# Low-rank inputs multiplied ahead of the norm, their token shift on GpSimd, and the mixer's norm and shift in two halves

## The chip, the core and the metric

The kernel runs on one NeuronCore of a Trainium2 chip. The metric is the device time of one execution in microseconds (us). Five engines work beside each other and meet through semaphores: TensorE (PE in the profile, with PEld for its weight loads), VectorE (DVE), ScalarE (ACT), GpSimd (POOL) and the queues that issue DMAs, most of them on SyncE (SP).

## The reference, cut to what matters

One inference step of a two-layer decoder, for 256 prompt tokens and 8 sequences of 8 new tokens: 320 columns in all. The change lies in layer 0, between the first feed-forward block and the RWKV-7 mixer:

```python
xn = rms_norm(h, mix_norm)
x_prev = concat([shift_prev, xn[:-1]])             # the token before; per sequence
xs = xn + (x_prev - xn) * mu                       # six mixes of each token with the one before
k = xs[1] @ w_k ; r, v alike
w = -softplus(-(w0 + tanh(xs[3] @ w1) @ w2)) - 0.5 # w1: 1024 x 64, w2: 64 x 1024
a = sigmoid(a0 + (xs[4] @ a1) @ a2)                # a1: 1024 x 64, a2: 64 x 1024
```

## The kernel before, in words

All activations lie transposed: 1024 features as 8 tiles of 128 partitions, 320 tokens in the free dimension. `h` is the residual stream, `xn` the normed input, `df` (buffer `A_(0)`) the difference to the token before. A dense product takes its weights in slabs of 1024 x 256 through four slots. Each slab is loaded, split by ScalarE (`hi`, the rounded copy) and VectorE (`lo`, the rest) into two parts, and multiplied in three passes (`mm3`, lines L722 to L724). The inputs of k, r and v are split in the same way: VectorE mixes (`mixed_raw`), ScalarE makes the high part (`high_inputs`), VectorE the low part (`mixed_low`). Each engine runs its list in program order, so an instruction that waits holds up all behind it on its engine.

Results of TensorE go to 8 banks of PSUM, taken in turn. `plan_tiles` numbers the tiles and says who frees each ("a" ScalarE, "d" VectorE); `begin(t)` waits until tile t - 8 has been freed.

After the feed-forward block the order was this. TensorE sums the squares in columns (L876), turns the old shift rows (`shift_in`, L883) and spreads the root mean square over 128 partitions (`rms_mix0`, L890, L892). VectorE norms eight tiles (L2080, `mixer_norm`) and forms `df` in two halves (L2177 to L2180). Then it goes through `mixed_input("k")` (L2183 for `mixed_raw`, L2034 for `mixed_low`), the low part of slab k.1, the eight mixes of r, and the copies of the first two k tiles (`k_out(0)`, L2204). TensorE meanwhile multiplies the low-rank pair in fp32: `wa1` with `xn` (L900), then `wa1_mu` with `df` (L905), into one tile. Then it takes slab k.0, the 16 tiles of the pair's second product (`wa2`, L917), and slabs k.1 to k.3. ScalarE takes the tanh (L1671) of the first product behind all of `high_inputs("k")` (L1667), and the sigmoids (L1678) of the second. GpSimd scales `wa1` by `mu` to `wa1_mu` (L2801).

```python
mixed_input("k")
lo(first_slab["k"] + 1)
...
for m in range(DT):
    mixed_raw("r", m)
k_out(0)
```

Tile 6 of the 16 tiles of `wa2` uses the bank of the first k tile, which `k_out(0)` frees. The low-rank weights lie in slot 2, so slab k.3 can be loaded into it only when all tiles of `wa2` are done.

Of the kernel before, what the change touches and what calls it, by code (L numbers as in the profile page):

```python
# [7 lines left out]
P = 128  # L8
D = 1024
DT = D // P  # L10
# [29 lines left out]
def plan_tiles():  # L40
# [210 lines left out]
def build(nc, A, O):  # L251
    first, owner = plan_tiles()

    def tl(name, m):

        return first[name] + m if name in first else first[f"{name}.{m // 2}"] + m % 2

# [16 lines left out]
    with ExitStack() as ctx:  # L274
# [63 lines left out]
        shT = sm(DT * BS).rearrange("p (m b) -> p m b", m=DT)  # L338
# [35 lines left out]
        def cols(w, k0, k1, c0, n):  # L374
            return w[k0 * P:k1 * P, c0:c0 + n].rearrange("(k p) m -> p k m", p=P)

# [164 lines left out]
        def _(sp):  # L541
# [58 lines left out]
            def other_consts():  # L600
# [10 lines left out]
                 (tile_done, first["wa2"] + 2 * DT))  # L611
# [94 lines left out]
        def _(pe):  # L706
# [33 lines left out]
            def gemm(name, x_hi, x_lo, ready=None, norm_name=None, parts=range(4)):  # L740

                for q in parts:
                    s = first_slab[name] + q
                    split(s)
                    t = tl(name, 2 * q)
# [3 lines left out]
                    for k, mt in order:  # L749
                        if k == 0:  # L750
                            begin(t + mt)
# [4 lines left out]
                        mm = mm3(bank(t + mt, T), s, k, mt, x_hi[:, k, :], x_lo[:, k, :], k == 0, k == DT - 1)  # L756
# [114 lines left out]
            ffn(0)  # L871
            t = first["norm_mix0"]
# [4 lines left out]
            end(mm)  # L877
            pe.wait_ge(S("consts_in"), 16)
# [6 lines left out]
            end(mm)  # L885
            t = first["rms_mix0"]
# [8 lines left out]
            t = first["wa1"]  # L895
            begin(t)
            pe.wait_ge(S(f"slab{LORA}"), low_rank[1])
# [10 lines left out]
            def mixed_gemm(name, *parts):  # L908
                gemm(name, xs_hi[name], AR_(mix_buf[name]), (S("xs_split"), "krv".index(name) * DT), parts=parts)

            mixed_gemm("k", 0)
            act_done(first["wa1"])
            for m in range(DT):
                for e, pr in enumerate((slice(0, HD), slice(HD, P))):
                    t = first["wa2"] + 2 * m + e
                    begin(t)
                    end(pe.matmul(bank(t, T), wa2[pr, m * P:(m + 1) * P], root[pr, :], start=True, stop=True))  # L917
            mixed_gemm("k", 1, 2, 3)
# [637 lines left out]
        def _(act):  # L1556
            def filled(t):
                act.wait_ge(tile_done, t + 1)
# [21 lines left out]
            def next_input(name, src, m):  # L1580

                act.wait_ge(dve_freed, freed["d"][first[src] + m + 1])
                if name in gain:
                    high(name, m)
                square(name, m)

# [76 lines left out]
            def high_inputs(name):  # L1663

                for m in range(DT):
                    act.wait_ge(S("xs_raw"), mixes.index(name) * DT + m + 1)
                    act.activation(xs_hi[name][:, m, :], A_(mix_buf[name])[:, m, :], ACT.Copy).then_inc(S("xs_hi"), 1)  # L1667

            high_inputs("k")
            filled(first["wa1"])  # L1670
            act.activation(root[0:HD, :], bank(first["wa1"], T, HD), ACT.Tanh)  # L1671
            act.activation(root[HD:P, :], ps[HD:P, first["wa1"] % 8, 0:T], ACT.Copy).then_inc(act_freed, 1)
            hi(first_slab["k"] + 2)
            for m in range(DT):
                for e, (out, bias) in enumerate(((A_(6), "rw_w0"), (A_(7), "rw_a0"))):
                    t = first["wa2"] + 2 * m + e
# [338 lines left out]
        def _(dve):  # L2015
# [55 lines left out]
            def mixer_norm(param):  # L2071
# [848 lines left out]
```

## Time and profile before

| | us |
|---|---|
| median of 3 runs | 1607.17 (1606.51 to 1610.16) |
| span of the profiled execution, first to last instruction | 1605.8 |
| TensorE busy | 1562.1 |
| VectorE busy | 974.1 |
| ScalarE busy | 688.6 |
| GpSimd busy | 94.3 |

The span leaves out what lies around the first and the last instruction. The profiled execution's whole time is not listed; the median is 1.4 us above its span. "Busy" counts the time in which an engine had an instruction in work. An fp32 product stands as two passes per matmul in the profile, and once in the listings of the program.

### The profile page before, as it was taken

What the parts mean: (1) busy time and instruction counts of PE and PEld (TensorE: products, weight loads), DVE (VectorE), ACT (ScalarE), POOL (GpSimd) and SP (SyncE); (2) the same over time, 40 slices, a digit from 0 to 9 for tenths busy, and PEclk for the clock granted to TensorE, in tenths of its full rate; (3) what the DMA queues carried; (4) which work ended last, traced back from release to release, by engine and by line L of the source; (5) the groups of instructions that cost most, each with busy time, mean ns of one, the idle gap of its engine ahead of it and who ended that gap; (6) DMA issues with size and microseconds to landing.
All of it is one profiled execution on the core that took longest, in us unless ns stands there. A gap on an engine that the chain in (4) does not pass through costs nothing.

```text
span 1605.8 us, 34794 instructions
## 1 busy us (share of the span) xinstructions
PE 1562.1 (97%) x14400; PEld 1470.5 (92%) x14400; DVE 974.1 (61%) x1539; ACT 688.6 (43%) x1048; POOL 94.3 (6%) x129
## 2 busy tenths in 40 slices
PE   7999999998999999999999999999999999999997
PEld 7999997997888899999999999999777769999997
DVE  6655436686886575554467655546767766655532
ACT  5443325564656544433343443333445544433321
POOL 0000000002322100000002430000000000000000
PEclk9999999999999999999999999999999999999999
DMA  7444452430100554444545544447689984444441
GB/s 234 157 155 139 141 180 68 153 109 16 30 17 18 165 170 157 145 137 154 163 128 181 164 151 142 144 153 256 232 308 385 387 289 132 140 149 157 142 154 53
DMA packets 207199, 255.02 MB, mean 159 GB/s; under 512 B 17858, under 2 KB 188114, under 8 KB 206946
## 3 DMA queue, kind: packets, MB, share of 16 engines
q1 hardware_dynamic: 203426, 247.64, 46.0%
q0 software_dynamic: 3648, 5.57, 1.4%
q8 instruction: 96, 1.57, 0.4%
q14 instruction: 29, 0.24, 0.0%
HBM read 246.84 MB, written 6.35 MB: 158 GB/s over the span
## 4 chain that ended last, share of the span: by engine, by line
PE 89%; DVE 7%; ACT 2%; issue 1%; DMA 1%; SPq 0%; DVEq 0%
PE ps L722 23%; PE ps L723 23%; PE ps L724 23%; PE ps L1017 4%; PE ps L1012 3%; PE ps L1358 3%; PE ps L1447 2%; PE ps L774 1%; DVE ring_r L2034 1%; DVE arena L2183 1%; PE ps L1442 1%; PE ps L1152 1%; PE ps L1168 1%; PE ps L1043 1%; PE ps L1374 0%
## 5 line engine op out<-in xcount | busy, mean ns | idle before, releaser
L722 PE MATMUL ps<-arena_r,ring_r 128*128 128x320 f32 (+1 forms) x2016 | 625.8, 310 | 0.0
L724 PE MATMUL ps<-arena_r,ring_r 128*128 128x320 f32 (+1 forms) x2016 | 623.3, 309 | 0.0
L2034 DVE TENSOR_TENSOR ring_r<-ring,ring_r 128x2048 fp32r<-128x2048 f32 (+1 forms) x130 | 291.3, 2242 | 254.2 <-ACT ring_r L1564 148.4
L722 PEld LDWEIGHTS ps<-arena_r,ring_r 128*128 128x128 f32 x2016 | 379.8, 188 | 3.9 <-issue 3.0
L724 PEld LDWEIGHTS ps<-arena_r,ring_r 128*128 128x128 f32 x2016 | 379.8, 188 | 0.0
L723 PE MATMUL ps<-arena_r,ring_r 128*128 128x320 f32 x1136 | 351.0, 309 | 0.0
L723 PE MATMUL ps<-xn_r,ring_r 128*128 128x320 f32 (+2 forms) x880 | 272.3, 309 | 0.0
L723 PEld LDWEIGHTS ps<-arena_r,ring_r 128*128 128x128 f32 x1136 | 213.2, 188 | 0.2
L2034 DVE TENSOR_TENSOR arena_r<-arena,arena_r (+3 forms) x155 | 141.5, 923 | 109.8 <-ACT arena_r L1564 49.1
L1564 ACT ACTIVATE ring_r<-ring 128x2048 fp32r<-128x2048 f32 (+1 forms) x70 | 128.3, 1834 | 130.0 <-DMA ring<-in_ffn_w_out 90.3
L722 PE MATMUL ps<-arena_r 128*128 128x320 f32 x592 | 183.2, 309 | 0.0
L724 PE MATMUL ps<-arena_r 128*128 128x320 f32 x592 | 182.9, 309 | 0.0
L723 PEld LDWEIGHTS ps<-xn_r,ring_r 128*128 128x128 f32 x880 | 166.7, 189 | 0.2
L1608 ACT ACTIVATE ring_r<-ring 128x2048 fp32r<-128x2048 f32 x60 | 114.0, 1900 | 8.6 <-DMA out_k_sample<-arena 8.3
L1619 ACT ACTIVATE arena_r<-arena (+1 forms) x80 | 37.1, 472 | 174.9 <-DVE arena L2109 174.9
L722 PEld LDWEIGHTS ps<-arena_r 128*128 128x128 f32 x592 | 111.1, 188 | 0.1
L724 PEld LDWEIGHTS ps<-arena_r 128*128 128x128 f32 x592 | 111.1, 188 | 0.0
L1614 ACT ACTIVATE arena<-arena 128x320 f32<-128x320 f32 x80 | 36.6, 472 | 146.1 <-DVE arena L2098 146.0
L723 PE MATMUL ps<-arena_r 128*128 128x320 f32 x304 | 93.9, 309 | 0.0
L723 PE MATMUL ps<-xn_r,arena_r 128*128 128x320 f32 x288 | 89.0, 309 | 0.0
L1358 PE MATMUL ps<-const,ring 128*128 128x128 f32 x512 | 67.1, 277 | 0.3 <-ACT arena L1915 0.3
L1358 PEld LDWEIGHTS ps<-const,ring 128*128 128x128 f32 x512 | 55.9, 140 | 11.6 <-issue 10.4
(365 smaller groups left out, 1877.9 us busy)
## 6 DMA issues: line engine op xcount, KB each, us to landing
ring<-in_ffn_w_in SPq DMA_DIRECT2D x67, 1024.0 KB, 5.1
arena<-in_cache_v SPq DMA_DIRECT2D x64, 512.0 KB, 6.5
ring<-in_cache_k SPq DMA_DIRECT2D x64, 512.0 KB, 5.6
ring<-in_ffn_w_out SPq DMA_DIRECT2D x24, 1024.0 KB, 5.2
arena<-in_ffn_w_in SPq DMA_DIRECT2D x21, 1024.0 KB, 5.1
ring<-in_rw_w_rkv SPq DMA_DIRECT2D x11, 1024.0 KB, 5.2
ring<-in_ffn_w_out SPq DMA_DIRECT2D x12, 768.0 KB, 4.3
arena<-in_ffn_w_out SPq DMA_DIRECT2D x8, 1024.0 KB, 5.2
```

What stands on the lines that cost most here:

```text
L722: pe.matmul(out, part(s, 1)[:, k, cs], x_hi, start=first_, stop=False)
L723: pe.matmul(out, part(s, 1)[:, k, cs], x_lo, start=False, stop=False)
L724: return pe.matmul(out, part(s, 0)[:, k, cs], x_hi, start=False, stop=last)
L1012: return pe.matmul(out, lhsT, rhs, start=start, stop=stop)
L1017: mm = pe.matmul(out(pr), lhsT(pr), rhs(pr), start=start, stop=stop)
L1358: mm = pe.transpose(ps[:, turn_bank(b, j, half), m * P:(m + 1) * P], k_page(b, j)[:, (4 * half + m) * P:(4 * half + m + 1) * P], ident)
L1447: mm = pe.matmul(ps[32 * g:32 * g + 32, bk, c0:c0 + 256], q_cur[b % 2][:, (2 * g + r) * 32:(2 * g + r + 1) * 32], k_feat[u % 2][:, 2 * g + ...
L1564: act.activation(part(s, 1), raw(s), ACT.Copy).then_inc(S("w_hi"), 1)
L1608: act.activation(part(s0 + j + 2, 1), raw(s0 + j + 2), ACT.Copy).then_inc(S("w_hi"), 1)
L1614: act.activation(sg[:, j + mt, :], sg[:, j + mt, :], ACT.Silu).then_inc(S("silu_ready"), 1)
L1619: act.activation(hid_hi[:, bass.ds(i * 4 + f, 1), :], hid[:, bass.ds(i * 4 + f, 1), :], ACT.Copy).then_inc(S("hid_hi"), 1)
L2034: return TT(out, x, high.bitcast(F32), ALU.subtract)
```

## The change

The first low-rank product no longer waits for the norm. It rests on two facts: the norm multiplies a whole token by one number, and the shift moves whole tokens, so both may be applied to the product's columns instead of its inputs.

- ScalarE writes `raw_in`, `h` times the gain of the norm, tile by tile as the feed-forward block ends. The 8 old shift rows stand behind it as columns 320 to 327.
- TensorE multiplies `wa1` by `raw_in` in pieces between the steps of the norm, and `wa1_mu` by all 328 columns of `raw_in` into a second tile.
- ScalarE copies the spread root mean square (`rs`) and both products (`lora_sum`, `lora_prev`) to SBUF, and loads the table of tanh ahead. GpSimd applies norm and shift to them in six operations. The tanh stands between the fifth and the sixth of ScalarE's high parts of k.
- VectorE norms and shifts tiles 0 to 3, mixes them for k, and only then norms and shifts tiles 4 to 7.
- The 16 tiles of `wa2` are done in two groups of 8: behind slab k.0, and in the middle of slab k.1.

```diff
@@ plan_tiles
-    add("rms_mix0", 1)
-    add("wa1", 1, "a")
+    add("rms_mix0", 1, "a")
+    add("wa1", 2, "a")
     add("k.0", 2)
-    add("wa2", 2 * DT, "a")
-    for q in range(1, 4):
+    add("wa2_0", DT, "a")
+    add("k.1", 1)
+    add("wa2_1", DT, "a")
+    add("k.1b", 1)
+    for q in range(2, 4):
         add(f"k.{q}", 2)
@@ tensor
             ffn(0)
+            def lora_raw(*ks):
+                for k in ks:
+                    pe.wait_ge(S("raw_in"), k + 1)
+                    mm = pe.matmul(bank(lora, T), wa1[:, k, :], raw_in[:, k, 0:T], start=(k == 0), stop=(k == DT - 1))
+                return mm
...
+            lora_raw(0, 1, 2)
             t = first["norm_mix0"]
...
+            lora_raw(3, 4)
             t = first["shift_in"]
...
+            lora_raw(5)
             t = first["rms_mix0"]
...
+            end(lora_raw(6, 7))
+            begin(lora + 1)
+            pe.wait_ge(S("lora_scaled"), 2)
+            dve_done(first["shift_in"])
             for k in range(DT):
-                pe.wait_ge(S("xn_raw"), k + 1)
-                pe.matmul(bank(t, T), wa1[:, k, :], xn[:, k, :], start=(k == 0), stop=False)
-            pe.wait_ge(S("lora_scaled"), 2)
-            for k in range(DT):
-                if k % 4 == 0:
-                    pe.wait_ge(S("df_ready"), k // 4 + 1)
-                mm = pe.matmul(bank(t, T), wa1_mu[:, k, :], A_(0)[:, k, :], start=False, stop=(k == DT - 1))
+                mm = pe.matmul(bank(lora + 1, TX), wa1_mu[:, k, :], raw_in[:, k, :], start=(k == 0), stop=(k == DT - 1))
             end(mm)
...
             mixed_gemm("k", 0)
-            act_done(first["wa1"])
...
-            mixed_gemm("k", 1, 2, 3)
+            lora_out(0)
+            mixed_gemm("k", 1, between=lambda: lora_out(1))
+            mixed_gemm("k", 2, 3)
@@ scalar
+            def raw_input(m):
+                act.activation(raw_in[:, m, 0:T], h[:, m, :], ACT.Copy, scale=prm("mix_norm", m)).then_inc(S("raw_in"), 1)
...
+            filled(first["rms_mix0"])
+            act.wait_ge(S("xn_raw"), 4)
+            act.activation(rs[:, :], bank(first["rms_mix0"], T), ACT.Copy).then_inc(act_freed, 1)
+            filled(lora)
+            act.activation(lora_sum, bank(lora, T), ACT.Copy).then_inc(act_freed, 1)
+            filled(lora + 1)
+            act.activation(lora_prev, bank(lora + 1, TX), ACT.Copy).then_inc(act_freed, 1)
+            act.activation(fstat[:, 0, 0:1], eps, ACT.Tanh)
...
-            high_inputs("k")
-            filled(first["wa1"])
-            act.activation(root[0:HD, :], bank(first["wa1"], T, HD), ACT.Tanh)
-            act.activation(root[HD:P, :], ps[HD:P, first["wa1"] % 8, 0:T], ACT.Copy).then_inc(act_freed, 1)
+            high_inputs("k", range(0, 5))
+            act.wait_ge(S("lora_summed"), 3)
+            act.activation(lora_sum[0:HD, :], lora_sum[0:HD, :], ACT.Tanh).then_inc(S("lora_tanh"), 1)
+            high_inputs("k", range(5, DT))
@@ vector
+            normed(range(0, 4), bank(first["rms_mix0"], T))
+            shifted(slice(0, 4))
+            dve.wait_ge(S("df_ready"), 1)
+            for m in range(4):
+                mixed_raw("k", m)
+                if m >= 2:
+                    mixed_low("k", m - 2)
+            dve.wait_ge(act_freed, freed["a"][first["rms_mix0"] + 1])
+            normed(range(4, DT), rs[:, :])
+            mixed_low("k", 2)
+            mixed_low("k", 3)
+            shifted(slice(4, DT))
             dve.wait_ge(S("df_ready"), 2)
-            mixed_input("k")
+            for m in range(4, DT):
+                mixed_raw("k", m)
+                if m >= 6:
+                    mixed_low("k", m - 2)
+            mixed_low("k", DT - 2)
+            mixed_low("k", DT - 1)
             lo(first_slab["k"] + 1)
@@ gpsimd
+            pool.wait_ge(act_freed, freed["a"][first["wa1"] + 2])
+            pool.tensor_tensor(lora_prev[:, 0:T], lora_prev[:, 0:T], rs[:, :], ALU.mult).then_inc(S("lora_normed"), 1)
+            pool.tensor_tensor(lora_sum, lora_sum, rs[:, :], ALU.mult).then_inc(S("lora_normed"), 1)
+            pool.wait_ge(S("lora_normed"), 2)
+            pool.tensor_tensor(lora_sum, lora_sum, lora_prev[:, 0:T], ALU.subtract).then_inc(S("lora_normed"), 1)
+            pool.wait_ge(S("lora_normed"), 3)
+            for to, x in ((lora_sum[:, 1:TP], lora_prev[:, 0:TP - 1]), (lora_rest[:, :, 1:QS], prev_rest[:, :, 0:QS - 1]),
+                          (lora_rest[:, :, 0], lora_prev[:, T:TX])):
+                pool.tensor_tensor(to, to, x, ALU.add).then_inc(S("lora_summed"), 1)
```

How this moves the instructions is best seen in the built programs (each row is an instruction, with the line of its own kernel; a line number of the changed kernel is some 14 to 80 higher than that of the same code before). On TensorE, behind the last pass of the feed-forward block, there stood:

```order
935 L876 MATMUL ps<-const,root 128x1 x3
936 L883 MATMUL ps<-const,arena 128x8 x8
937 L890 MATMUL ps<-const,small 128x128 x2
938 L892 MATMUL ps<-const,small 128x64
939 L900 MATMUL ps<-xn,ring 128x320 x8
940 L905 MATMUL ps<-arena,ring 128x320 x8
```

and now there stands:

```order
935 L895 MATMUL ps<-arena,ring 128x320 x3
936 L905 MATMUL ps<-const,root 128x1 x3
937 L895 MATMUL ps<-arena,ring 128x320 x2
938 L913 MATMUL ps<-const,arena 128x8 x8
939 L895 MATMUL ps<-arena,ring 128x320
940 L921 MATMUL ps<-const,small 128x128 x2
941 L923 MATMUL ps<-const,small 128x64
942 L895 MATMUL ps<-arena,ring 128x320 x2
943 L931 MATMUL ps<-arena,ring 128x328 x8
```

The eight products with `wa1` now lie around the three small steps of the norm, six of them ahead of the spread root mean square.

On VectorE, from the norm to the first slab split behind it, the changed kernel has (L2131 norms, L2228 to L2231 shift, L2234 mixes, L2083 makes a low part or splits a slab):

```order
96 L2131 SCALAR_TENSOR_TENSOR xn<-h,par,ps 128x320 x4
97 L2228 TENSOR_TENSOR arena<-xn 128x4x255
98 L2229 TENSOR_SCALAR arena<-xn 128x4
99 L2230 TENSOR_TENSOR arena<-xn 128x4x8x7
100 L2231 TENSOR_TENSOR arena<-arena,xn 128x4x8
101 L2234 SCALAR_TENSOR_TENSOR arena<-arena,par,xn 128x320 x3
102 L2083 TENSOR_TENSOR arena_r<-arena,arena_r 128x320
103 L2234 SCALAR_TENSOR_TENSOR arena<-arena,par,xn 128x320
104 L2083 TENSOR_TENSOR arena_r<-arena,arena_r 128x320
105 L2131 SCALAR_TENSOR_TENSOR xn<-h,par,rs 128x320 x4
```

The first low parts (102, 104) moved ahead of the norm of tiles 4 to 7 (105), which together with its shift stood ahead of them before; nothing was added or taken from this stretch.

On ScalarE, behind the split of slab k.1, the changed kernel has (L1716 makes the high parts of k; before, they followed that split directly):

```order
81 L1597 ACTIVATE ring_r<-ring 128x2048
82 L1705 ACTIVATE rs<-ps 128x320
83 L1707 ACTIVATE root<-ps 128x320
84 L1709 ACTIVATE arena<-ps 128x328
85 L1710 ACT_TABLE_LOAD
86 L1710 ACTIVATE fstat<-small 128x1
87 L1716 ACTIVATE arena_r<-arena 128x320 x5
88 L1720 ACTIVATE root<-root 64x320
89 L1716 ACTIVATE arena_r<-arena 128x320 x3
```

Five rows (82 to 86) now stand ahead of the first high part of k.

## Rows read from the trace of the kernel before

**Rows 1.** The page: the span, and the busy time of each engine.

```profile
span 1605.8 us, 34794 instructions
...
PE 1562.1 (97%) x14400; PEld 1470.5 (92%) x14400; DVE 974.1 (61%) x1539; ACT 688.6 (43%) x1048; POOL 94.3 (6%) x129
```

**Rows 2.** Busy time by stretch; the third last number is TensorE's granted clock.

```profile
252.00:258.80 6.80, 6.07 (x23) 4.66 (x24) 3.96 (x10) 2.06 (x2) 0.00 (x0) 0.50 0.33 115
...
280.00:340.00 60.00, 59.93 (x418) 57.51 (x416) 44.34 (x58) 35.51 (x54) 1.23 (x2) 1.00 0.43 142
...
507.00:515.00 8.00, 8.00 (x143) 7.40 (x142) 4.17 (x8) 5.31 (x10) 3.31 (x4) 0.57 0.01 3
```

**Rows 3.** TensorE in order of time: start, us, line, tiles, passes, idle before.

```profile
249.44 0.31 PE L724 MATMUL ps<-arena_r,ring_r 128*128 128x320 f32 x1
251.51 0.97 PE L876 MATMUL ps<-const,root 128*128 128x1 f32 x6 [1.76 <-DVEq L2064]
252.41 1.02 PE L883 MATMUL ps<-const,arena 8*128 8x8 f32 x8
253.36 1.22 PE L890 MATMUL ps<-const,small 128*128 128x128 f32 x4
...
255.94 5.97 PE L900 MATMUL ps<-xn,ring 128*128 128x320 f32 x16 [0.73 <-DVE xn L2080]
261.74 0.43 PE L905 MATMUL ps<-arena,ring 128*128 128x320 f32 x1
...
265.81 0.55 PE L722 MATMUL ps<-arena_r 128*128 128x320 f32 x1
```

**Rows 4.** VectorE in order of time, the same columns.

```profile
255.24 3.76 DVE L2080 SCALAR_TENSOR_TENSOR xn<-h,par,ps 128x320 f32<-128x320 f32 x8 [1.54 <-PE ps L892]
259.15 1.22 DVE L2177 TENSOR_TENSOR arena<-xn 128x1020 f32<-128x1020 f32 x1 [0.15 <-DVE xn L2080]
...
260.79 1.21 DVE L2177 TENSOR_TENSOR arena<-xn 128x1020 f32<-128x1020 f32 x1
...
262.54 1.48 DVE L2183 SCALAR_TENSOR_TENSOR arena<-arena,par,xn 128x320 f32<-128x320 f32 x3
263.93 0.48 DVE L2034 TENSOR_TENSOR arena_r<-arena,arena_r 128x320 fp32r<-128x320 f32 x1
...
269.46 2.28 DVE L2034 TENSOR_TENSOR ring_r<-ring,ring_r 128x2048 fp32r<-128x2048 f32 x1
...
275.58 0.88 DVE L2204 COPY arena<-ps 128x320 f32<-128x320 f32 x2
```

**Rows 5.** TensorE at the outputs of the low-rank pair and the slab after.

```profile
276.11 3.35 PE L917 MATMUL ps<-root,ring 64*128 64x320 f32 x20 [1.05 <-DVE arena L2204]
279.40 0.42 PE L722 MATMUL ps<-arena_r,ring_r 128*128 128x320 f32 x1
```

**Rows 6.** ScalarE in order of time, the same columns.

```profile
263.12 1.39 ACT L1667 ACTIVATE arena_r<-arena 128x320 fp32r<-128x320 f32 x3 [8.54 <-DVE arena L2183]
...
268.86 1.28 ACT L1671 ACT_TABLE_LOAD   x1
270.15 0.43 ACT L1671 ACTIVATE root<-ps 64x320 f32<-64x320 f32 x1
270.60 0.43 ACT L1672 ACTIVATE root<-ps 64x320 f32<-64x320 f32 x1
...
284.63 1.92 ACT L1564 ACTIVATE ring_r<-ring 128x2048 fp32r<-128x2048 f32 x1 [0.52 <-DMA ring<-in_rw_w_rkv]
```

**Rows 7.** GpSimd, and VectorE beside its second row, in order of time.

```profile
237.37 2.04 POOL L2801 TENSOR_TENSOR ring<-ring,par 128x512 f32<-128x512 f32 x2 [236.73 <-DMA ring<-in_rw_a]
...
371.59 3.44 POOL L2827 TENSOR_TENSOR ring<-xn,const 128x512 f32<-128x512 f32 x2 [2.17 <-ACT xn L1774]
...
371.54 0.69 DVE L2366 TENSOR_TENSOR extra<-xn,const 128x512 f32<-128x512 f32 x1 [0.48 <-ACT xn L1774]
372.27 1.64 DVE L2367 TENSOR_TENSOR extra<-extra,const 128x512 f32<-128x512 f32 x1
```

More of the change, by code:

```diff
@@ L375, in cols @@
             return w[k0 * P:k1 * P, c0:c0 + n].rearrange("(k p) m -> p k m", p=P)
+        TX = T + BS
+        raw_in = arena[:, o_v:o_v + DT * TX].rearrange("p (m t) -> p m t", m=DT)
+        shT = raw_in[:, :, T:TX]
+        lora_sum, lora_prev = root, arena[:, o_v + DT * TX:o_v + (DT + 1) * TX]
+        assert o_v + (DT + 1) * TX <= o_xh
         def slot_(slot, r=False):
@@ L738, in norm, with gemm @@
                 end(pe.matmul(bank(t, T), ones, root[:, :], start=True, stop=True))
-            def gemm(name, x_hi, x_lo, ready=None, norm_name=None, parts=range(4)):
+            def gemm(name, x_hi, x_lo, ready=None, norm_name=None, parts=range(4), between=None):
                 for q in parts:
@@ L871, in _ @@
             ffn(0)
+            lora = first["wa1"]
+            def lora_raw(*ks):
[3 more added lines that the diff above has]
+                return mm
+            begin(lora)
+            pe.wait_ge(S(f"slab{LORA}"), low_rank[1])
+            lora_raw(0, 1, 2)
             t = first["norm_mix0"]
@@ L893, in _, with mixed_gemm, lora_out @@
                           start=True, stop=True))
[L895 to L897 removed]
+            end(lora_raw(6, 7))
+            begin(lora + 1)
+            pe.wait_ge(S("lora_scaled"), 2)
+            dve_done(first["shift_in"])
             for k in range(DT):
[L899 to L918 removed]
+                mm = pe.matmul(bank(lora + 1, TX), wa1_mu[:, k, :], raw_in[:, k, :], start=(k == 0), stop=(k == DT - 1))
+            end(mm)
+            def mixed_gemm(name, *parts, between=None):
+                gemm(name, xs_hi[name], AR_(mix_buf[name]), (S("xs_split"), "krv".index(name) * DT), parts=parts,
+                     between=between)
+            def lora_out(half):
+                pe.wait_ge(S("lora_tanh"), 1)
+                for m in range(4 * half, 4 * half + 4):
+                    for e, pr in enumerate((slice(0, HD), slice(HD, P))):
+                        t = lora_tile(m, e)
+                        begin(t)
+                        end(pe.matmul(bank(t, T), wa2[pr, m * P:(m + 1) * P], lora_sum[pr, :], start=True, stop=True))
+            mixed_gemm("k", 0)
+            lora_out(0)
+            mixed_gemm("k", 1, between=lambda: lora_out(1))
+            mixed_gemm("k", 2, 3)
             pe.wait_ge(S("shift_cols"), 1)
@@ L1556, in _ @@
         def _(act):
+            lora = first["wa1"]
             def filled(t):
@@ L1675, in _ @@
                 for e, (out, bias) in enumerate(((A_(6), "rw_w0"), (A_(7), "rw_a0"))):
-                    t = first["wa2"] + 2 * m + e
+                    t = lora_tile(m, e)
                     filled(t)
@@ L2075, in mixer_norm, with normed @@
                 filled(first["shift_in"])
-                free(CP(shT.rearrange("p m b -> p (m b)"), bank(first["shift_in"], DT * BS)))
-                t = first["rms_mix0"]
-                filled(t)
-                for m in range(DT):
-                    ins = STT(xn[:, m, :], h[:, m, :], prm(param, m, 0), bank(t, T), ALU.mult, ALU.mult)
-                    ins.then_inc(S("xn_raw"), 1)
-                dve.wait_ge(S("xn_raw"), DT)
-                dve.sem_inc(dve_freed, 1)
+                free(CP(shT, bank(first["shift_in"], DT * BS).rearrange("p (m b) -> p m b", m=DT)))
+                filled(first["rms_mix0"])
+            def normed(ms, rms):
+                for m in ms:
+                    STT(xn[:, m, :], h[:, m, :], prm("mix_norm", m, 0), rms, ALU.mult, ALU.mult
+                        ).then_inc(S("xn_raw"), 1)
+                dve.wait_ge(S("xn_raw"), ms[-1] + 1)
             def ffn(n):
@@ L2171, in _ @@
             ffn(0)
[L2172 removed]
+            mixer_norm()
             xs_sample = xn[:, :, TP:T].rearrange("p m (b t) -> p m b t", b=BS)
```

43 lines of the change are left out of this document (27 added, 16 removed).

## The prediction

> **What bounds the kernel now.** I read the page first: TensorE is busy for 1562.1 of 1605.8 us [rows 1]. So a change can win only where TensorE stands still or does work that can go, and it loses wherever it makes TensorE stand. The view by stretch shows no room in the k and r slabs (59.93 of 60 us busy) and two kinds of loss elsewhere: stretches at a granted clock of 0.50 [rows 2], which is 1.2 of its two levels of 1.2 and 2.4 GHz, and waits. I then went through the place of the change engine by engine in order of time.
>
> TensorE [rows 3] ends the feed-forward block at 249.44 + 0.15 = 249.59, waits 1.76 us for the sum of squares, does the small steps of the norm from 251.51 to about 255.2, waits 0.73 us, multiplies the low-rank pair from 255.94 to 265.8, and begins slab k.0 at 265.81. Its clock fell at about 252.0, 2.4 us after the block's last pass, and was back at 258.9, 2.9 us after it had taken up products of 320 columns.
>
> VectorE [rows 4] norms from 255.24, shifts from 259.15, and makes the first low part of k at 263.93, so the first tile of k was ready 1.4 us before TensorE came for it. To this point the low-rank pair is the later one. But VectorE then works without a pause to 269.46 (low parts done) and to 275.58, where the first k tile is copied out of its bank. That copy is what ends TensorE's next wait: TensorE has issued k.0 and six of the 16 output tiles of the pair, stands 1.05 us, and goes on at 276.11 with ten more tiles to 279.40, when slab k.1 begins [rows 5]. From there it doesn't stop. So two engines in turn decide this place: TensorE up to 265.8, and **VectorE from 255.24 to 275.6**. The end of the kernel moves with the second, the moment at which the first k bank comes free.
>
> **The change, part by part.** *The head, on TensorE.* A product of 320 columns costs two passes. At full clock the 16 passes of L905 start from 261.74 on, the last just ahead of the slab at 265.81, so 15 steps of 0.27 and 0.54 a product [rows 3]. Three products from 249.59 take 1.6 us and are done at 251.2, ahead of the norm at 251.51: nothing lost. The three that come between the small steps do delay the spread root mean square, by 3 x 0.54 = 1.6 us. Against that the small steps from 252.41 to 255.24 ran at half clock; if the products now keep TensorE at 2.4 GHz they take between half their 2.83 us and all of it. VectorE's norm then begins between 252.4 + 1.4 + 1.6 = 255.4 and 256.9; I take 255.6, since the wait ahead of the fall is gone. It matters little, as the next step shows.
>
> *The second product and ScalarE.* Two more `raw_in` products and 16 passes of 328 columns (0.276 each, 4.4 us) follow from about 255.3. TensorE is through at 255.3 + 1.1 + 4.4 + 0.2 for the tail = 261.0. ScalarE's high parts of k now stand behind it: the copy of `lora_prev` (0.45, as from 270.15 to 270.60), the table of tanh (1.28) and a one-column tanh (I allow 0.1), then 0.47 for the first high part [rows 6]. That is 261.0 + 2.3 = 263.3. VectorE has its first three mixes at 255.6 + 4 x 0.47 + 0.15 + 1.64 + 0.1 + 1.4 = 260.8 [rows 4], and its next instruction is the first low part. So it stands for some 2.5 us, with the norm of tiles 4 to 7 queued behind it. The first low part starts at 263.35, 0.6 ahead of the 263.93 of before.
>
> The row has the table load as 1.28 us with the next activation 0.01 behind it [rows 6]. The Trainium skill ("ScalarE: Activation LUTs", section "What ACT_TABLE_LOAD costs") counts 1283 ns for the load and some 1380 ns for a drain, together 2.66 us a switch. By the page the sum would be 1.4 us higher; the row decides, and shows no drain.
>
> *VectorE behind it.* Before, 5.53 us passed from the first low part to the slab split at 269.46 [rows 4]. Now the second half of norm and shift lies in that stretch: four norms of 0.47 (1.88), a wait of 0.15, a half of the shift (259.15 to 260.79, 1.64) and 0.11 until the next mix: 3.78. So the split comes at 263.35 + 5.53 + 3.78 = 272.66, **3.2 us late**. Its 6.12 us to the first copy of a k bank are unchanged, as their instructions are. The copy stands at 278.8 and not at 275.58.
>
> *GpSimd.* It starts at 261.5. Alone it took 1.02 us for 512 columns [rows 7], so 0.64 for 320: two multiplications, a difference and 319 columns of additions are about 3 us, 5 at the 1.72 a piece of its second row. They end by 264.6 to 266.6. ScalarE wants them only behind its fifth high part, which waits for a mix at about 270: cover of at least 3.5 us. But they aren't free for VectorE. Beside a GpSimd multiplication a VectorE instruction with both inputs in SBUF took 1.64 us where its like of the same size took 0.69 [rows 7]: 0.95 us for 512 columns. Scaled to 320 that is 0.6 an operation. The two multiplications fall into VectorE's wait; the difference and the additions fall on low parts and mixes. Bounds: nothing, and twice 0.6 with some 0.3 for the two short additions, 1.5. I take 0.7, about half, since the difference has started when the first low part comes.
>
> The Trainium skill ("SBUF — State Buffer", section "SBUF: two separate sides") says that GpSimd and a VectorE operation with two SBUF inputs lock one pair of ports, and that the later one blocks fully. The row agrees in direction. By the page as the upper case each of the four operations would be waited for whole.
>
> *The tiles of the pair's output.* The same 16 tiles and 48 passes of k.1 are done as before, in another order; tiles 6 and 7 still use the banks of the first two k tiles. From the released tile 6 to the start of k.2 the issue time is unchanged (3.3 us and one slab). The slab k.3 is loaded only when the last `wa2` tile is done, now in the middle of k.1, 7 us behind tile 6 and no more than 3.5 us before k.2. Before, its split began on ScalarE at 284.63, 5.2 us behind 279.40 [rows 5, 6]; now 5.2 + 1.9 + 2.3 of load and splits end some 1 us before k.3 is wanted, 3.5 + 7.0 us on. Zero, with thin cover.
>
> *The clock.* TensorE now stands from 261.0 to 263.9, has gaps in k.0, and stands again from about 276.7 (k.0 and 12 half-height passes done) to 279.3. The first wait costs nothing, as k.0 is paced by VectorE. The second one does if the clock falls at its end: it fell 2.4 us after the last pass and came back 2.9 us after the next dense ones [rows 3]. At half clock such a stretch costs half of 2.9 to 6.8 us [rows 2], 1.5 to 3.4. Bounds 0 and 3.4. I take 1.0, near an even chance of the small one, for the clock stayed up through the wait of 1.05.
>
> **The sum.** VectorE 3.2, ports 0.7, clock 1.0: +4.9 us. Against the span of 1605.8 that gives 1610.7. The median of the runs lies 1.4 above this span, so **1612.1 us**.
>
> **The rivals.** *The clock falls more often* (chance 0.13): either already among the small steps, as before at 252.0, or for a whole 6.8 us at k.1. Then all that hangs on `lora_prev` comes up to 3.4 us later, or k.1 does: +7.5, 1614.7. For it: TensorE works there with columns of 1, 8 and 128. Against: the wait of 1.76 is filled.
>
> *The loss is given back* (0.19). The half-clock stretch 507 to 515 and its fellow [rows 2] lie where the work is small; if later times make one fall away, up to 3.4 us come back, and with no port conflict 3.2 shrinks to about +1 or less: 1608.
>
> *Faster* (0.08): the head wins and VectorE isn't what follows. TensorE begins k.0 at 263.9, 1.9 us earlier. If the copy of the first k bank kept pace (before 273.7), all would move by that: 1605.3. It needs 5 us less on VectorE than I count, and the rows show no pause to save.
>
> *The sums come late* and the tanh holds up the last high parts: needs GpSimd to take over 8 us instead of 3 to 5. It is in the upper range.
>
> **How the numbers follow.** My forecast has 0.60 and its own range is +3.2 to +6.5, 1610.4 to 1613.7. Eight in ten reach from +1.2 (the loss half given back) to +8.3 (both clock terms): 1608.4 to 1615.5. The runs of before differ by 3.6 us, so 0.2% (3.2 us) is what a measurement can tell from no change. Above +3.2 lie 0.13 and nearly all of the 0.60: slower 0.71. Faster by over 0.2% needs the faster rival's 1.9 and a stretch of half clock gone besides: 0.06 of its 0.08. Within: 0.23, the rest.
>
> **What would show it.** In the changed kernel: the first `raw_in` products before 251.3; the second product done near 261; VectorE waiting about 2.5 us on ScalarE ahead of the first low part, which starts near 263.4; the first k bank copied near 279, and TensorE waiting 2.5 us there rather than 1.05; a granted clock of 1.00 from 252 to 261; VectorE operations stretched beside GpSimd. I am wrong if the first high part of k doesn't stand behind the table load, if the first k bank is copied by 276, or if TensorE doesn't wait for it.

## The result, and the profile after

The changed kernel takes 1614.03 us (median of 10 runs, 1611.64 to 1617.05), the kernel before 1606.55 in 10 runs (1604.32 to 1614.3). The ratio is 1.0046, with a 95% interval of 1.0036 to 1.0057: slower by 7.4 us, 5.8 to 9.2. The forecast was 1612.1, slower by 4.9, with a range of 1610.4 to 1613.7. The measured time lies 0.3 above that range and inside the one for eight in ten, which ended at 1615.5. The profiled execution has a span 5.7 us longer than that of before, 1611.5 against 1605.8 [rows 1]:

```profile
span 1611.5 us, 34806 instructions
...
PE 1565.1 (97%) x14400; PEld 1471.6 (91%) x14400; DVE 976.5 (61%) x1539; ACT 692.8 (43%) x1059; POOL 100.1 (6%) x135
```

TensorE at the place of the change, in order of time (start, us, line, tiles, passes, and in brackets the idle time before and what ended it):

```profile
249.20 1.77 PE L895 MATMUL ps<-arena,ring 128*128 128x320 f32 x6
251.18 0.80 PE L905 MATMUL ps<-const,root 128*128 128x1 f32 x6 [0.21 <-DVEq L2113]
...
256.41 1.82 PE L931 MATMUL ps<-arena,ring 128*128 128x328 f32 x6
...
264.65 0.38 PE L737 MATMUL ps<-arena_r 128*128 128x320 f32 x1 [3.67 <-DVE arena_r L2083]
...
276.05 1.89 PE L945 MATMUL ps<-root,ring 64*128 64x320 f32 x12
280.50 1.20 PE L945 MATMUL ps<-root,ring 64*128 64x320 f32 x4 [2.57 <-DVE arena L2255]
...
289.23 0.42 PE L737 MATMUL ps<-arena_r,ring_r 128*128 128x320 f32 x1
```

The six passes of L895 at 249.20 fill the wait that stood ahead of the norm, and the second low-rank product (L931) is done at 261.0, where the first slab could have begun. It begins at 264.65, behind VectorE, against 265.81 in [rows 3]. Then the six output tiles from 276.05 are followed by a wait of 2.57 us for the copy of the first k bank, in place of the 1.05 of [rows 5]. The second half of slab k.1 begins at 289.23. Before, with the same work done, it began at 283.02, the 25th of its 48 passes:

```profile
283.02 0.31 PE L722 MATMUL ps<-arena_r,ring_r 128*128 128x320 f32 x1
```

The place is 6.2 us late. Counted from VectorE's last residual add, which the changed kernel reached 0.4 us sooner (249.40 against 249.79), it is 6.6 us late.

VectorE:

```profile
249.40 0.49 DVE L2196 SCALAR_TENSOR_TENSOR h<-ps,h 128x320 f32<-128x320 f32 x1
...
255.33 1.92 DVE L2131 SCALAR_TENSOR_TENSOR xn<-h,par,ps 128x320 f32<-128x320 f32 x4 [1.32 <-PE ps L923]
...
263.37 1.13 DVE L2083 TENSOR_TENSOR arena_r<-arena,arena_r 128x320 fp32r<-128x320 f32 x1 [2.84 <-ACT arena_r L1716]
264.43 1.01 DVE L2234 SCALAR_TENSOR_TENSOR arena<-arena,par,xn 128x320 f32<-128x320 f32 x1
...
265.87 1.93 DVE L2131 SCALAR_TENSOR_TENSOR xn<-h,par,rs 128x320 f32<-128x320 f32 x4
...
273.86 2.28 DVE L2083 TENSOR_TENSOR ring_r<-ring,ring_r 128x2048 fp32r<-128x2048 f32 x1
...
279.97 0.88 DVE L2255 COPY arena<-ps 128x320 f32<-128x320 f32 x2
```

It norms at 255.33 (255.24 in [rows 4]), stands 2.84 us ahead of the first low part of k at 263.37, makes that part in 1.13 us and the next mix in 1.01 (0.48 and 0.55 before), and only then norms tiles 4 to 7 (L2131 at 265.87). The slab split is 4.4 us late (273.86 against 269.46), and so is the first bank (279.97 against 275.58). ScalarE tells why it stood, and GpSimd why it was slow:

```profile
261.02 0.44 ACT L1709 ACTIVATE arena<-ps 128x328 f32<-128x328 f32 x1 [2.90 <-PE ps L931]
261.48 1.28 ACT L1710 ACT_TABLE_LOAD   x1
262.77 0.20 ACT L1710 ACTIVATE fstat<-small 128x1 f32<-128x1 f32 x1
262.88 1.17 ACT L1716 ACTIVATE arena_r<-arena 128x320 fp32r<-128x320 f32 x3
```

```profile
261.54 0.86 POOL L2876 TENSOR_TENSOR arena<-arena,rs 128x320 f32<-128x320 f32 x1 [22.30 <-ACT arena L1709]
...
263.29 0.86 POOL L2879 TENSOR_TENSOR root<-root,arena 128x320 f32<-128x320 f32 x1
264.23 1.79 POOL L2883 TENSOR_TENSOR root<-root,arena 128x255 f32<-128x255 f32 x3
...
378.05 3.44 POOL L2907 TENSOR_TENSOR ring<-xn,const 128x512 f32<-128x512 f32 x2 [2.17 <-ACT xn L1823]
```

The copy of `lora_prev`, the table load, the small tanh and then the first high part, without a gap. The difference on GpSimd (L2879) and the additions (L2883) run from 263.3 to 266, beside the stretched rows of VectorE. An operation of 320 columns takes 0.86. The last row is the first masked product of the state stage (L2907): 6.46 us behind the 371.59 of [rows 7]. By then all of the loss has come about.

The clock by stretch (the third last number):

```profile
252.00:261.00 9.00, 8.98 (x40) 5.98 (x40) 5.52 (x13) 2.83 (x4) 0.00 (x0) 1.00 0.19 68
265.80:271.80 6.00, 5.59 (x20) 4.74 (x18) 5.93 (x15) 0.96 (x4) 0.22 (x1) 0.50 0.02 4
...
282.40:285.50 3.10, 3.10 (x13) 3.10 (x13) 0.64 (x1) 0.00 (x0) 0.00 (x0) 0.50 0.00 0
...
504.00:508.00 4.00, 4.00 (x80) 3.61 (x82) 1.34 (x4) 2.83 (x8) 0.00 (x0) 0.57 0.02 5
1337.00:1347.00 10.00, 10.00 (x43) 10.00 (x44) 5.15 (x6) 3.65 (x5) 0.00 (x0) 0.50 0.31 105
```

It stayed up through the small steps of the norm (1.00 from 252 to 261), where it had fallen before [rows 2]. It fell in slab k.0, which is paced by VectorE, and at slab k.1, which isn't. Later both kernels have a stretch at half clock near 510 and one near 1340, and another at the very end. The first came out shorter (504 to 508) and the second longer (1337 to 1347).

### The profile page after: what moved, and what is told of

Read it like the earlier page. It is cut to its first block, busy times and chain, and to the rows that moved or that the text cites. A ratio compares the mean times of both kernels' runs of the same rounds, so it can differ in the third digit from the quotient of the medians.

```text
span 1611.5 us, 34806 instructions
## 1 busy us (share of the span) xinstructions
PE 1565.1 (97%) x14400; PEld 1471.6 (91%) x14400; DVE 976.5 (61%) x1539; ACT 692.8 (43%) x1059; POOL 100.1 (6%) x135
## 4 chain that ended last, share of the span: by engine, by line
PE 88%; DVE 7%; ACT 2%; DMA 2%; issue 1%; SPq 0%; DVEq 0%
PE ps L737 23%; PE ps L739 23%; PE ps L738 23%; PE ps L1049 4%; PE ps L1044 3%; PE ps L1390 3%; PE ps L1479 2%; PE ps L791 1%; DVE ring_r L2083 1%; DVE arena L2234 1%; PE ps L1075 1%; PE ps L1184 1%; PE ps L1200 1%; PE ps L1474 1%; DMA arena<-in_cache_v 0%
## 5 line engine op out<-in xcount | busy, mean ns | idle before, releaser
L2083 DVE TENSOR_TENSOR ring_r<-ring,ring_r 128x2048 fp32r<-128x2048 f32 (+1 forms) x130 | 291.3, 2242 | 255.0 <-ACT ring_r L1597 149.2
L2083 DVE TENSOR_TENSOR arena_r<-arena,arena_r (+3 forms) x155 | 142.6, 931 | 114.4 <-ACT arena_r L1597 49.8
L1654 ACT ACTIVATE arena<-arena 128x320 f32<-128x320 f32 x80 | 36.6, 472 | 146.0 <-DVE arena L2148 146.0
L1964 ACT ACTIVATE arena<-ps 128x512 f32<-128x512 f32 x64 | 38.1, 597 | 66.3 <-PE ps L1390 66.3
```

The costliest lines, as they stand in the source:

```text
L1654: act.activation(sg[:, j + mt, :], sg[:, j + mt, :], ACT.Silu).then_inc(S("silu_ready"), 1)
L1964: act.activation(k_feat[j // 2 % 2][:, 0:4, j % 2 * P:(j % 2 + 1) * P], ps[:, turn_bank(b, j, 0), :].rearrange("p (m t) -> p m t", m=4), A ...
L2083: return TT(out, x, high.bitcast(F32), ALU.subtract)
```

## The experiments

Three causes were on the table: **A**, VectorE's list, with half of norm and shift behind a low part that waits for ScalarE; **B**, VectorE's instructions that stretch beside GpSimd's (the prediction names the ports that the two share; "the ports" below); **C**, the clock that falls in TensorE's longer wait. Execution times of one kernel differ by 5 us and more from run to run, so beside each time three places of the profiled execution are given. "Head" is from the start of VectorE's last residual add of the feed-forward block to the start of its norm, "list" from there to the copy of the first k bank, "to the states" from the same residual add to GpSimd's first masked product.

| kernel | time against before (95%) | head | list | to the states |
|---|---|---|---|---|
| before | 1 | 5.45 | 20.34 | 121.8 |
| changed | 1.0046 (1.0036 to 1.0057) | 5.93 | 24.64 | 128.7 |
| e1 halves undone | 1.0025 (1.0008 to 1.0043) | 5.88 | 22.96 | 126.9 |
| e2 high parts first | 1.0035 (1.0022 to 1.0049) | 5.87 | 22.89 | 126.9 |
| e3 GpSimd on 8 columns | 1.0039 (1.0022 to 1.0057) | 5.90 | 23.42 | 127.3 |
| e4 wait filled | 1.0041 (1.0024 to 1.0058) | 5.88 | 24.64 | 128.6 |
| e5 table behind | 1.0051 (1.0032 to 1.007) | 6.02 | 25.07 | 127.4 |
| e6 copy early | 1.0029 (1.0015 to 1.0042) | 5.88 | 20.94 | 125.2 |
| e7 before, copy early | 0.9997 (0.9986 to 1.0008) | 4.26 | 19.21 | 121.0 |
| e8 = e2 + e6 | 1.0014 (1.0003 to 1.0024) | 5.88 | 20.15 | 124.9 |
| e9 = e8, products behind | 1.0009 (1.0000 to 1.0018) | 4.26 | 19.78 | 120.8 |
| e10 products behind | one run | 4.26 | 27.95 | 128.7 |
| e11 = e1 + e3 | one run | 5.88 | 20.49 | 123.0 |

**e1, the halves undone.** VectorE norms and shifts all eight tiles and then mixes, the rest stays as changed:

```diff
-            for m in range(4):
-                mixed_raw("k", m)
...
             dve.wait_ge(act_freed, freed["a"][first["rms_mix0"] + 1])
             normed(range(4, DT), rs[:, :])
-            mixed_low("k", 2)
-            mixed_low("k", 3)
             shifted(slice(4, DT))
+            mixed_input("k")
```

> The changed kernel with the two halves undone on VectorE alone: all eight tiles are normed and shifted, then k is mixed as before. Everything on TensorE, ScalarE and GpSimd stays as changed. Theory A (the halves cost, because the second half is queued behind a low part that waits for ScalarE): the first low part comes at about 264.1 without a wait, the first k bank is copied at 276 to 277 and not at 279.97, and the time is 1 to 3 us above before instead of 7.4. Theory B (GpSimd's use of the ports and the clock do it alone): the copy stays near 279 to 280 and the time 6 to 8 us above before.

VectorE in order of time:

```profile
255.14 1.92 DVE L2131 SCALAR_TENSOR_TENSOR xn<-h,par,ps 128x320 f32<-128x320 f32 x4 [1.32 <-PE ps L923]
...
261.96 0.82 DVE L2229 TENSOR_SCALAR arena<-xn 128x4 f32<-128x4 f32 x1
...
263.91 2.62 DVE L2234 SCALAR_TENSOR_TENSOR arena<-arena,par,xn 128x320 f32<-128x320 f32 x3
...
278.10 0.87 DVE L2255 COPY arena<-ps 128x320 f32<-128x320 f32 x2
```

There is no wait, but the list is 22.96, not the 21 to 22 that A alone had. An operation on four columns takes 0.82 us (0.17 in the kernel before, at L2178), three mixes 2.62 (1.48 in [rows 4]), the shift of the eight old rows 0.86 (0.21): the GpSimd operations now meet four or five of VectorE's instructions and stretch them by 2.5 us in all. So undoing the halves takes 1.7 us from the list: cause A goes, and cause B grows. The clock stayed up at k.1 as well, and its second half begins 3.3 us sooner behind the last residual add than in the changed kernel (36.6 against 39.8). At the states 1.8 of this is left, for the granted clock was 0.62 from 345 to 349.5. The time is 4.0 us above before (1.3 to 6.9), where A alone had 1 to 3.

**e2, the high parts first.**

```diff
+            high_inputs("k", range(0, 4))
             filled(lora + 1)
             act.activation(lora_prev, bank(lora + 1, TX), ACT.Copy).then_inc(act_freed, 1)
             act.activation(fstat[:, 0, 0:1], eps, ACT.Tanh)
...
-            high_inputs("k", range(0, 5))
+            high_inputs("k", range(4, 5))
```

> The changed kernel with ScalarE's high parts of k tiles 0 to 3 ahead of the copy of lora_prev and of the table load. Theory A (VectorE's 2.84 us of waiting at the first low part is for ScalarE's list): the first low part comes at 260.6, the wait is gone, the first k bank is copied at 276 to 277.5, the time is 1 to 3 us above before. Theory B (ports): GpSimd's six operations begin 1.6 us later and still fall on VectorE, so only their cost of 1.2 us stays in any case. If VectorE's wait were no cause of the loss, the copy would stay near 280.

```profile
254.72 1.92 DVE L2131 SCALAR_TENSOR_TENSOR xn<-h,par,ps 128x320 f32<-128x320 f32 x4 [1.32 <-PE ps L923]
...
259.84 0.48 DVE L2083 TENSOR_TENSOR arena_r<-arena,arena_r 128x320 fp32r<-128x320 f32 x1
...
261.10 3.15 DVE L2131 SCALAR_TENSOR_TENSOR xn<-h,par,rs 128x320 f32<-128x320 f32 x4
264.29 1.97 DVE L2083 TENSOR_TENSOR arena_r<-arena,arena_r 128x320 fp32r<-128x320 f32 x2
...
277.61 0.88 DVE L2255 COPY arena<-ps 128x320 f32<-128x320 f32 x2
```

The first low part follows the mixes at 259.84 with no wait, so the wait was ScalarE's order and nothing else. The list shrinks by 1.75 and not by 2.84, for the same reason as in e1: the four norms take 3.15 in place of 1.92 us, two low parts 1.97 in place of 0.89. The time is 5.6 us above before (3.5 to 7.9), which misses the 1 to 3 expected; the clock fell at k.1 in this kernel too, from 279.5 to 283.5.

**e3, GpSimd on 8 columns.** Its six operations keep their order and their signals, on 8 columns or fewer; for the other columns norm and shift of the low-rank products are left out.

```diff
-            pool.tensor_tensor(lora_sum, lora_sum, rs[:, :], ALU.mult).then_inc(S("lora_normed"), 1)
+            pool.tensor_tensor(lora_sum[:, 0:BS], lora_sum[:, 0:BS], rs[:, 0:BS], ALU.mult).then_inc(S("lora_normed"), 1)
```

> The changed kernel with GpSimd's six operations on 8 columns or fewer in place of 320, so norm and shift of the low-rank products are left out for the other columns. Theory B (ports): VectorE's low part and mix beside them shrink from 1.13 and 1.01 to 0.48 and 0.55 us, the first k bank is copied at about 278.8 instead of 279.97, the time is 1.2 us under the changed kernel's, some 6 above before. If the ports cost nothing, neither the rows nor the time change; if they cost it all, the time is within 2 us of before.

```profile
264.42 0.49 DVE L2083 TENSOR_TENSOR arena_r<-arena,arena_r 128x320 fp32r<-128x320 f32 x1 [2.84 <-ACT arena_r L1716]
264.83 0.55 DVE L2234 SCALAR_TENSOR_TENSOR arena<-arena,par,xn 128x320 f32<-128x320 f32 x1
...
279.80 0.88 DVE L2255 COPY arena<-ps 128x320 f32<-128x320 f32 x2
```

The wait of 2.84 is as before, the low part and the mix are back at 0.49 and 0.55, and the list is 23.42: the ports cost the changed kernel 1.22 us, and A, what is left against 20.34, 3.08. Its time can't be told from the changed kernel's.

**e11, both together.** The halves undone as in e1, and GpSimd on 8 columns as in e3 (with the same part left out).

> The kernel with the halves undone and, besides, GpSimd's operations on 8 columns or fewer (norm and shift of the low-rank products left out for the rest). With neither the wait nor the ports, VectorE should be as before: the first k bank copied 20.3 to 20.6 us behind the norm's start, as in the kernel before (20.34), against 22.96 with the whole operations. If it stays at 22 or more, something else than the ports stretches VectorE's instructions.

```profile
256.52 1.92 DVE L2131 SCALAR_TENSOR_TENSOR xn<-h,par,ps 128x320 f32<-128x320 f32 x4 [1.32 <-PE ps L923]
...
277.01 0.88 DVE L2255 COPY arena<-ps 128x320 f32<-128x320 f32 x2
```

20.49 against 20.34: with neither the wait nor the ports 0.15 of the 4.30 is left. The stretch in e1 was GpSimd's, 2.47 us. "To the states" is still 1.2 above before, of which 0.4 is the longer head.

**e4, the wait filled.** The first six products of the pair's output are done twice.

```diff
+                        if m < 3:
+                            pe.matmul(bank(t, T), wa2[pr, m * P:(m + 1) * P], lora_sum[pr, :], start=True, stop=True)
                         end(pe.matmul(bank(t, T), wa2[pr, m * P:(m + 1) * P], lora_sum[pr, :], start=True, stop=True))
```

> The changed kernel with the first six products of the pair's output done twice (the same result written over itself), 12 passes or 1.9 us more on TensorE in its wait for the first k bank. Theory C (the clock falls because of this wait and costs 1.8 us at slab k.1): the wait shrinks from 2.57 to about 0.7 us, the granted clock stays 1.00 from 279 to 290, slab k.1 takes 3.5 us a half, the time is 1.5 to 2 us under the changed kernel's. If the clock has nothing to do with the wait, it falls again and the time is unchanged, 7.4 above before.

TensorE at the end of its wait and at the second half of slab k.1, and then the busy time and clock by stretch:

```profile
280.73 1.20 PE L947 MATMUL ps<-root,ring 64*128 64x320 f32 x4 [0.83 <-DVE arena L2257]
...
287.92 0.42 PE L737 MATMUL ps<-arena_r,ring_r 128*128 128x320 f32 x1
```

```profile
279.00:340.00 61.00, 60.08 (x411) 56.34 (x409) 43.47 (x57) 35.17 (x58) 1.23 (x2) 1.00 0.41 133
347.00:351.00 4.00, 4.00 (x17) 4.00 (x18) 3.93 (x9) 3.97 (x2) 0.00 (x0) 0.57 0.33 115
```

The wait is 0.83, the clock stays up through slab k.1, and its second half begins 1.3 us earlier than in the changed kernel, 1.6 earlier behind the last residual add. From the end of the wait to this half 7.19 us pass here (280.73 to 287.92), 8.73 in the changed kernel (280.50 to 289.23) and 6.91 in the kernel before (276.11 to 283.02). So the fallen clock cost 1.5 us at k.1, and 0.3 is there without it: the output tiles now come in two groups with k.1 split around them.

But "to the states" is 128.6, as without the edit: in this execution the clock was at 0.57 from 347 to 351, where it had stood at 1.00 in the kernel before and the changed one. That the edit moved the stretch there isn't shown, since e1, e6 and e8 have one between 342 and 350 too. C fits the place in this execution: with a shorter wait the clock stayed up. But the wait alone doesn't decide it: behind the same wait the clock fell in e3 (2.58 us) and in e2 (1.26), and stayed up in e1 (0.93) and e10 (2.33). The gain of 1.5 to 2 us that C expected doesn't show in the time, which can't be told from the changed kernel's.

**e5, the table behind.** The line with the small tanh is dropped.

> The changed kernel without the one-column tanh that loads the table early, so that the load comes just ahead of the tanh itself, behind the fifth high part. Theory A: the first low part comes 1.4 us earlier (262.0), but the load now holds up the last three high parts, and VectorE waits some 0.8 us for the sixth; the first k bank is copied 0.4 to 0.8 us sooner behind the norm's start than the changed kernel's 24.64 us, and the time can't be told from the changed kernel's. If the load in its old place were the whole of the 2.84 us wait with nothing to pay for it elsewhere, it would be 1.4 to 2 us.

The first low part came at 262.09, 1.5 us sooner against the norm's start, and the load stood ahead of the tanh at 271.17. VectorE waited 0.89 for the sixth high part, as expected. But the list became 25.07, longer by 0.43: with VectorE running sooner, GpSimd's multiplications fell on it as well. I had left that out. "To the states" is shorter than in the changed kernel all the same (127.4 against 128.7), for here the half clock lay in slab k.0 (0.51 from 263.5 to 277.5) and not at k.1. The time shows no gain from that.

**e6 and e7, the copies early.** In the changed kernel and in the kernel before:

```diff
+            k_out(0, 1)
             for m in range(DT):
                 mixed_raw("r", m)
-            k_out(0, 1)
```

> The changed kernel with VectorE's copies of the first two k banks ahead of its eight mixes for r (3.7 us). Theory A (the copy of the first k bank is what the end hangs on): the copy comes as soon as k.0 is done, near 276.2, TensorE no longer waits 2.57 us ahead of tile 6, slab k.1 begins at 278.6 in place of 281.63, the place in which the clock fell is gone, and the time is 3 to 5 us under the changed kernel's, 2.5 to 4.5 above before. Rival: the r mixes are late for ScalarE or something else and TensorE waits elsewhere; then the time stays 6 to 8 above before.

> The kernel before with the same exchange, its copies of the first two k banks ahead of the mixes for r. Theory A: TensorE's wait of 1.05 us ahead of the seventh output tile goes, slab k.1 begins at 278.35 in place of 279.40, the time is 1.0 us under before, hard to tell from no change. If the r mixes are missed elsewhere, 0 to 3 above.

e6 has its first bank copied at 275.86 and no wait ahead of the output tiles. A stretch of e6 far behind the change, busy time and clock:

```profile
1146.00:1155.00 9.00, 9.00 (x52) 4.97 (x51) 4.93 (x18) 4.37 (x11) 0.00 (x0) 0.50 0.31 109
```

"To the states" fell by 3.4 us, so what hung on the copy was real, within the 3 to 5. At the second half of k.1 it was 4.8 us (35.0 behind the last residual add in place of 39.8); between there and the states the granted clock was 0.57 from 342.5 to 346.5. Of this the runs show 1.0046 to 1.0029 or some 2.7 us, with intervals that overlap; in the profiled one the clock then fell for 9 us at 1146, which had been at 1.00 in the kernel before. e7 in order of time on VectorE:

```profile
248.70 0.49 DVE L2146 SCALAR_TENSOR_TENSOR h<-ps,h 128x320 f32<-128x320 f32 x1 [0.62 <-PE ps L724]
...
252.96 3.75 DVE L2080 SCALAR_TENSOR_TENSOR xn<-h,par,ps 128x320 f32<-128x320 f32 x8 [0.89 <-PE ps L892]
...
272.17 0.93 DVE L2204 COPY arena<-ps 128x320 f32<-128x320 f32 x2 [2.50 <-PE ps L724]
```

It lost its wait and came to the states 0.8 us sooner, but its norm began 1.2 us sooner too, so no gain of the exchange itself is shown; its time can't be told from before. It shows something else: the clock fell at 253.0 here, behind the small steps, which ran at full clock, and the norm began 4.26 behind the last residual add. The kernel before had 5.45 in its profiled execution and could have 4.26.

**e8, e9 and e10.** e8 joins e2 and e6. e9 besides moves the products of `raw_in` tiles 3 to 5 behind the spread root mean square; e10 does that alone in the changed kernel.

```diff
-            lora_raw(3, 4)
...
-            lora_raw(5)
...
-            end(lora_raw(6, 7))
+            end(lora_raw(3, 4, 5, 6, 7))
```

> The changed kernel with both exchanges: ScalarE's first four high parts ahead of the copy of lora_prev and the table load, and VectorE's copies of the first two k banks ahead of the mixes for r. Theory A: VectorE doesn't wait at the first low part, GpSimd's operations cost it 2.5 us, the first k bank is copied at about 274, slab k.0 ends near 272.8, TensorE has no wait there, and k.2 begins 1 to 2 us earlier than before's 286.5: time 0 to 2 us under before, apart from what the clock does. If the head of the change (its low-rank products out of the way of k.0) is worth nothing, it isn't under the kernel before with the copies early.

> The kernel with both exchanges (high parts first, copies of the k banks early), and the products of raw_in tiles 3 to 5 behind the spread root mean square in place of between the small steps. The three products are 1.6 us of TensorE: VectorE's norm begins 4.3 us behind its last residual add in place of 5.9, every later step of VectorE is 1.6 us earlier, the second low-rank product ends where it did. Theory A (VectorE's list sets the pace up to k.0): k.2 begins about 1.6 us earlier than without the move, and the time is 1.5 us lower, 0 to 1.5 under before. If TensorE with its products is what k.0 waits for, it gains nothing.

> The changed kernel with only the products of raw_in tiles 3 to 5 moved behind the spread root mean square. VectorE's norm begins 1.6 us earlier; but the first low part still waits for ScalarE behind the copy of lora_prev and the table load, so VectorE's wait there grows from 2.84 to about 4.4 us and the first k bank is copied at the same time behind the last residual add (30.6 us) as in the changed kernel. If VectorE's own work set the first low part, the copy would come 1.6 us earlier.

e8: no wait for ScalarE, a copy at 275.62 that waits 0.90 us for slab k.0, as that ran partly at half clock (271 to 276). With 1.0014 (0.5 to 3.9 us over) it isn't faster than before, where 0 to 2 under was expected. Nor is it under e7, the kernel before with the same exchange of copies (0.9997): by the expectation's own test, the head of the change is worth nothing here. e9 on VectorE, and its clock:

```profile
248.86 0.49 DVE L2194 SCALAR_TENSOR_TENSOR h<-ps,h 128x320 f32<-128x320 f32 x1 [0.25 <-PE ps L739]
...
253.12 1.92 DVE L2129 SCALAR_TENSOR_TENSOR xn<-h,par,ps 128x320 f32<-128x320 f32 x4 [0.89 <-PE ps L921]
...
272.90 0.88 DVE L2253 COPY arena<-ps 128x320 f32<-128x320 f32 x2
```

```profile
249.00:253.00 4.00, 3.79 (x26) 2.82 (x24) 1.65 (x5) 2.67 (x5) 0.00 (x0) 1.00 0.73 244
253.50:256.50 3.00, 3.00 (x8) 1.89 (x7) 2.97 (x7) 0.44 (x1) 0.00 (x0) 0.52 0.01 3
```

The head is 4.26, 1.6 shorter as expected, the list 19.78, and the states begin 1.0 us sooner than before. That is about the 121.0 of e7, which has none of the change. Its time is 1.0009 of before: level or up to 3 us over, not 0 to 1.5 under. e10, the same move where ScalarE is what VectorE waits for:

```profile
264.60 1.13 DVE L2081 TENSOR_TENSOR arena_r<-arena,arena_r 128x320 fp32r<-128x320 f32 x1 [6.15 <-ACT arena_r L1714]
...
281.21 0.88 DVE L2253 COPY arena<-ps 128x320 f32<-128x320 f32 x2
```

The wait grew to 6.15 us, more than the 4.4 expected, and the list by 3.3. The move gained nothing, as expected, and the first bank came 1.6 us later behind the residual add (32.2 against 30.6), not expected: the clock fell at 253.6 in e9 and e10 alike, just behind the small steps, which now had no products between them. So the products ran at half clock, and the second product ended later. At the second half of k.1 only 0.1 of the 1.6 us is left (40.0 behind the residual add against 39.8), as the clock didn't fall there.

## Why the prediction was right, and where it was off

*What bounds the place.* Right. The copy of the first k bank is what TensorE waits for, before and after, and e6 took 3.4 us of it back by moving that copy alone. Of the signs named in the prediction all came, the copy 1 us later than forecast (279.97), and none of those against it.

*The head.* Half right. The norm began at 255.33 (255.6 forecast), the products kept the clock up. But the sum set this against a head of 5.45 that had itself lost 1.2 us to the clock. By e7 and e9 the three products cost 1.6 us wherever the clock is up without them. The sum had nothing for it. It may be a part of what separates the 7.4 us of the runs from the 5.7 of the two profiled executions; that was not measured. Another part is which execution was profiled: that of the changed kernel took 1613.12, 0.9 under the median.

*The second product and ScalarE.* Right to 0.1 us: the product ended at 261.0, the first low part started at 263.37 (263.35 forecast), the small tanh began 0.01 us behind the table load, with no drain between.

*VectorE behind it.* Right: 3.2 forecast; e3 gives 3.08. Shown by e2, e1 and e11 together.

*GpSimd.* The mechanism was right, the size too small: 0.7 forecast, 1.22 by e3. A GpSimd operation of 320 columns took 0.86, not the 0.64 that I scaled from 512. A fixed part doesn't explain it, as the first three operations of e3, on 8 columns, took 0.20 each. The row that I scaled has a second input of another form, a column of `mu` repeated over 64 places; whether that is the reason was not tested. The tanh was never late, as forecast. In e1 GpSimd's first operation ran thus:

```profile
261.35 1.42 POOL L2865 TENSOR_TENSOR arena<-arena,rs 128x320 f32<-128x320 f32 x1 [22.22 <-ACT arena L1709]
```

It ended at 262.77, and VectorE's 4-column operation, begun at 261.96, at 262.78. That the later of two operations waits whole, as the Trainium skill has it ("SBUF — State Buffer", section "SBUF: two separate sides"), agrees with these rows.

*The tiles of the pair's output.* Put at nothing, and 0.3 by e4 (7.19 against 6.91 from the end of the wait to the second half of k.1).

*The clock.* 1.0 forecast at k.1 as a chance of 1.5; it came, and the stretch of 3.1 us there cost 1.5 (8.73 against 7.19). That it hangs on the wait isn't shown: e4 fits, but e10 waited 2.33 us there without a fall, and e2 1.26 with one. Nor is it shown that filling the wait would gain nothing in the end: in the one execution of e4 that was profiled the clock fell elsewhere.

*The rivals.* "The clock falls more often" was priced at +7.5 (its own terms, 3.2, 0.7 and 3.4, make 7.3), next to the 7.4 measured. That agreement is luck: the clock stayed up among the small steps, and its stretch at k.1 was 3.1 us long, not 6.8. "Given back" and "faster" didn't come: 6.46 us were still missing at the states, and only 0.8 came back behind them.

So the terms that were mis-sized are the ports (0.7, measured 1.22), the clock (1.0, measured 1.54) and the output tiles (0, measured 0.28). With the 0.1 by which the norm began later, 3.1 + 1.2 + 1.5 + 0.3 + 0.1 makes 6.2 at k.1, against 4.9 forecast. Counted from the last residual add, the head is 0.5 and not 0.1, and the sum 6.6. What stays open is the last 1 to 2 us between the profiled pair and the runs.

## What to carry to other kernels

Work taken off the engine that seems late gains nothing when another engine's list, unbroken since long before, sets the next wait; read on to the second wait and follow that one back. Splitting a list in halves is safe only if nothing in the first half waits for an engine that has been given new work ahead of it: here one copy and one table load stood in front, and four norms stood behind. An operation on GpSimd isn't off VectorE's path merely because nothing waits for its result.

## What the runs showed of the hardware that I had not expected

- With both engines at work, the cost of GpSimd's six operations to VectorE was 1.2 us where the two multiplications fell into a pause of VectorE (the changed kernel against e3), and 2.5 us where none did (e1 against e11): a 4-column operation of 0.17 took 0.82. GpSimd's own operations grow as well: its first took 0.86 in the pause and 1.42 beside VectorE in e1.
- Stretches at half clock come and go in places that no edit touched. In the profiled executions the clock fell at 345 to 349 us in e1 (not before), at 347 to 351 in e4, at 1146 to 1155 in e6, each 4 to 9 us long with granted clocks of 0.50 to 0.62; a gain of 1.6 us at k.1, counted from the last residual add, was gone at the states (e4). For a kernel that is bound by TensorE, a place in the trace tells what an edit did, the whole time only what the edit and the clock did together.
- With three products of 320 columns between the small steps the clock stood at 1.00 from 252 to 261 in the changed kernel. Without them it fell at 252.0 among the steps (before) or at 253.0 to 253.6 just behind them (e7, e9 and e10). The products delayed the norm by 1.6 us, and the fall among the steps had cost it 1.2.
